# An encoder step on eight cores: the 64 sample rows go through TensorE as 128-column stationary operands, and their attention runs one place earlier

## The diff under test

Four things. The sample's buffers that serve as stationary operands (`FXs`, `F1s`, `hTs`) get 64 spare columns at the end, zeroed once, and a stationary operand of the sample is now 128 columns wide: its own 64 and the 64 of the next chunk. Rows 64 to 127 of the result are not read. In `pr` with li 0 it therefore waits for all of the sample's mixer output, and in `d` for the next chunk of `hs`. Second, in period 6, `pf` of subtile 3 goes before `pr` of subtile 0, the sample's `pf`, `so` and `pr` go one place ahead, the last before `pr` of subtile 3. Third, in ring B the pieces `mo0` and `mo1` come before the last down piece `d12` and no longer behind it. Fourth, `so` loads nothing ahead; the two loads of ring A that it triggered (the next tile's `in_v`, `in_c0`) are put after `pr` of subtile 3.

```diff
@@ -66,9 +66,7 @@
             sa += ["in_v"]
         sb += ["gu%d" % j for j in range(11)]
         if t < NT - 1:
-            sb += DN
-        if t + 1 == ST:
-            sb += ["mo0", "mo1"]
+            sb += DN[:5] + ["mo0", "mo1"] + DN[5:] if t + 1 == ST else DN
     return sa + DN[:4], sb + DN[4:]
 
 
@@ -413,7 +411,7 @@
         self.put("ss", t)
 
     def so(self):
-        self.piece["so"] = self.use("sv")
+        self.piece["so"] = self.use("sv", 0, 0)
         self.take("so")
         self.end(self.piece["so"], self.mark("so"))
         self.give("so", self.mark("so_copy"))
@@ -634,8 +632,11 @@
         d(3)
         self.zone, self.pairs = (range(4, 7), (4,)) if smp_f else (range(4, 8), (4, 6))
         pc = [use("vw0"), use("vw1")]
+        if smp:
+            self.pf(t, 3)
         self.pr(t, 0, 1, pc)
-        self.pf(t, 3)
+        if not smp:
+            self.pf(t, 3)
         d = down(1)
         d(5)
         if smp:
@@ -643,17 +644,19 @@
         self.pr(t, 1, 1, pc)
         d(6)
         self.xf(t, 0, 1)
+        if smp:
+            self.pf(t, 4)
         self.pr(t, 2, 1, pc)
+        if smp:
+            self.so()
         d(5)
         self.xf(t, 1, 1)
         if smp:
-            self.pf(t, 4)
+            self.pr(t, 4, 1, [use("mo0", 1), use("mo1", 1, 1)])
         self.pr(t, 3, 1, pc)
         if smp:
-            self.so()
+            self.ahead(0, self.piece["so"][1] + 2)
         d(6)
-        if smp:
-            self.pr(t, 4, 1, [use("mo0", 1), use("mo1", 1, 1)])
         self.zone, self.pairs = range(8), (0, 2, 4, 6)
 
 
@@ -771,10 +774,13 @@
         den = T("den", [128, 5, 4], F32)
         rdn = T("rdn", [128, 5, 4], F32)
         xs_sb = T("xs_sb", [64, D], F32)
-        FXs = T("FXs", [128, 8, 64], BF16)
+        FXs_w = T("FXs", [128, 576], BF16)
+        FXs = FXs_w[:, 0:512].rearrange("p (c t) -> p c t", c=8)
         F0s = T("F0s", [128, 8, 64], BF16)
-        F1s = T("F1s", [128, 8, 64], BF16)
-        hTs = T("hTs", [128, NKF, 64], BF16)
+        F1s_w = T("F1s", [128, 576], BF16)
+        F1s = F1s_w[:, 0:512].rearrange("p (c t) -> p c t", c=8)
+        hTs_w = T("hTs", [128, NKF * 64 + 64], BF16)
+        hTs = hTs_w[:, 0:NKF * 64].rearrange("p (c t) -> p c t", c=NKF)
         v_ln_s = T("v_ln_s", [64, 512], BF16)
         cxs = T("cxs", [128, 2, 34], F32)
         ps = st.enter_context(nc.psum_tensor("bank", [128, 4096], F32))
@@ -790,6 +796,10 @@
         qk_st = [flat(hT[:, 4 + 8 * n:12 + 8 * n, :]) for n in range(2)]
         vw_st = [flat(xbuf[1][:, 2 * n:2 * n + 2, :]).bitcast(BF16) for n in range(2)]
         KC = ((0, 4, 1, 5, 2, 6, 7, 3), tuple(range(8)))
+
+        def wide(buf, c):
+
+            return buf[:, c * 64:c * 64 + 128]
 
         def rows(j):
             return 64 if j == 4 else 128
@@ -844,7 +854,7 @@
                     for f in freed(u):
                         pe.wait_ge(*f)
                     for kc in range(8):
-                        i = e.matmul(b[0:rows(j), :], lhsT=x[:, kc, :], rhs=w[:, kc * 512:(kc + 1) * 512], start=kc == 0, stop=kc == 7)
+                        i = e.matmul(b, lhsT=x[:, kc, :] if j < 4 else wide(FXs_w, kc), rhs=w[:, kc * 512:(kc + 1) * 512], start=kc == 0, stop=kc == 7)
                     i.then_inc(sem["v"], 1)
 
                 elif k == "c":
@@ -885,7 +895,7 @@
                 elif k == "pr":
                     _, t, j, li = u
                     pcs = P.piece[u]
-                    src = FXs if j == 4 and li == 1 else mix_of(j)
+                    src = FXs_w if li == 1 else F1s_w
                     for hf in range(2):
                         b = bank(u + (hf,))
                         if pcs is None:
@@ -899,13 +909,14 @@
                             pe.wait_ge(*f)
                         if li == 1:
                             pe.wait_ge(*(at("so_copy") if j == 4 else at("pfeat", t, j)))
+                        if j == 4 and li == 0:
+                            pe.wait_ge(*at("smix_b", 3))
+                            pe.wait_ge(*at("smix_a", 3))
                         for n, kc in enumerate(KC[li]):
-                            if li == 0 and hf == 0:
-                                if j < 4:
-                                    pe.wait_ge(*at("mix_a" if kc < 4 else "mix_b", t, kc % 4))
-                                else:
-                                    pe.wait_ge(*at("smix_a" if kc < 4 else "smix_b", kc % 4))
-                            i = e.matmul(b[0:rows(j), :], lhsT=src[:, kc, :], rhs=w[:, kc * 512:(kc + 1) * 512], start=n == 0, stop=n == 7)
+                            if li == 0 and hf == 0 and j < 4:
+                                pe.wait_ge(*at("mix_a" if kc < 4 else "mix_b", t, kc % 4))
+                            i = e.matmul(b, lhsT=mix_of(j)[:, kc, :] if j < 4 else wide(src, kc), rhs=w[:, kc * 512:(kc + 1) * 512],
+                                         start=n == 0, stop=n == 7)
                         i.then_inc(sem["pr"], 1)
 
                 elif k == "xf":
@@ -984,12 +995,12 @@
                     for j in subs:
                         b = bank(("d", t, hf, j))
                         if j == 4:
-                            pe.wait_ge(*at("hs", kf))
+                            pe.wait_ge(*at("hs", min(kf + 1, NKF - 1)))
                         if kf == 0:
                             for f in freed(("d", t, hf, j)):
                                 pe.wait_ge(*f)
                         o = (kf % 8) * 512
-                        i = e.matmul(b[0:rows(j), :], lhsT=h_of(j)[:, kf, :], rhs=w[:, o:o + 512], start=kf == 0, stop=kf == NKF - 1)
+                        i = e.matmul(b, lhsT=h_of(j)[:, kf, :] if j < 4 else wide(hTs_w, kf), rhs=w[:, o:o + 512], start=kf == 0, stop=kf == NKF - 1)
                     i.then_inc(sem["d"], 1)
 
                 elif k == "mem":
@@ -1065,10 +1076,10 @@
                         for f in freed(("ss", g)):
                             pe.wait_ge(*f)
                         for h in range(4):
-                            b = bank(("ss", g), 2)[0:64, h * 256:(h + 1) * 256]
+                            b = bank(("ss", g), 2)[:, h * 256:(h + 1) * 256]
                             for dc in range(2):
                                 o = g * 2048 + (h * 2 + dc) * 256
-                                i = e.matmul(b, lhsT=FXs[:, h * 2 + dc, :], rhs=w[:, o:o + 256], start=dc == 0, stop=dc == 1)
+                                i = e.matmul(b, lhsT=wide(FXs_w, h * 2 + dc), rhs=w[:, o:o + 256], start=dc == 0, stop=dc == 1)
                         i.then_inc(sem["ss"], 1)
 
                 elif k == "so":
@@ -1485,6 +1496,8 @@
                                     channel_multiplier=1).then_inc(sem["const"], 1)
                     e.memset(mhalf[:], -0.5).then_inc(sem["const"], 1)
                     e.memset(halo_p[:], 0.0).then_inc(sem["const"], 1)
+                    for buf, n in ((FXs_w, 512), (F1s_w, 512), (hTs_w, NKF * 64)):
+                        e.memset(buf[:, n:n + 64], 0.0)
                     e.memset(ones[:], 1.0).then_inc(sem["const"], 1)
                     pool.wait_ge(*at("mhalf", 0))
```

## What the kernel has to compute

```python
def _layer(x, conv_prev, mem_k, mem_v, sgu_fn, ...):
    z = x @ w_in                                   # (b, s, 2560): u, v, gb, gc, xin of 512 each
    u, v, gb, gc, xin = split(z)
    v = _layernorm(v per head of 128)
    a_out = u * (masked w_s mixes v over 128 positions, + b_s)          # mixer A
    cx = gc * xin
    b_out = gb * (causal depthwise conv of width 3 over [conv_prev, cx])  # mixer B
    x = _layernorm(ALPHA * x + concat([a_out, b_out]) @ w_out)
    q = x @ w_q                                    # 4 heads of 256
    p = softmax(q @ mem_k.T * 256 ** -0.5)         # 256 memory tokens
    x = _layernorm(ALPHA * x + (p @ mem_v) @ w_mem_o)
    f = (silu(x @ w_gate) * (x @ w_up)) @ w_down   # 1024 -> 2816 -> 1024
    return _layernorm(ALPHA * x + f)

hp: x_prompt (8, 8192, 1024), memory keys and values projected from mem_prompt
hs: x_sample (16, 32, 1024), cached memory keys and values, cached conv rows
```

## Baseline

| what | value |
|---|---|
| time, median of 3 runs (lowest, highest) | 3422.66 us (3417.8, 3879.55) |
| the profiled execution's own time; its span on the slowest core | 3407.09 us; 3405.5 us |
| TensorE (PE) matmuls busy | 3276.0 us, 96% of the span, 16808 matmuls |
| VectorE (DVE), ScalarE (ACT), GpSimd (POOL) busy | 56%, 26%, 10% |
| chain that ended last | PE 86%, DMA 9%, DVE 2% |
| granted TensorE clock, mean of the slowest core | 0.978 |
| DMA | 601.45 MB, mean 177 GB/s |

### Its profile

One profiled execution on the slowest core, in us unless ns is written; L12 is line 12 of the kernel. 1 busy time (PEld: TensorE's weight loads), 2 busy tenths in 40 slices (PEclk: granted clock), 3 DMA queues, 4 the chain that ended last, 5 costly groups with the idle time before them and its releaser, 6 DMA issues.

```text
span 3405.5 us, 48420 instructions; the slowest of 8 cores (3366.7 to 3405.5 us)
## 1 busy us (share of the span) xinstructions
PE 3276.0 (96%) x16808; PEld 1537.0 (45%) x16808; DVE 1903.9 (56%) x3430; ACT 880.9 (26%) x1687; POOL 338.1 (10%) x355
## 2 busy tenths in 40 slices
PE   6897999999989999999999999999999999999998
PEld 2443444444444444444344444444444444444443
DVE  4454554655646466555465656655565665656463
ACT  1421322223122221322222223132322323232220
POOL 1111101101001010010000101000010100001000
PEclk9788999999999999999999999999999999999999
DMA  9799799478574845445346454545545354644443
GB/s 174 139 231 192 161 235 222 163 207 223 189 176 155 206 158 198 155 167 199 111 152 217 144 200 145 198 165 181 173 149 207 140 193 166 210 151 159 179 153 121
DMA packets 95741, 601.45 MB, mean 177 GB/s; under 512 B 10992, under 2 KB 13168, under 8 KB 35408
## 3 DMA queue, kind: packets, MB, share of 16 engines
q1 hardware_dynamic: 82272, 507.17, 42.5%
q0 software_dynamic: 11808, 87.17, 16.1%
q10 hardware_dynamic: 1424, 4.02, 0.4%
HBM read 620.58 MB, written 71.18 MB: 203 GB/s over the span
## 4 chain that ended last, share of the span: by engine, by line
PE 86%; DMA 9%; DVE 2%; issue 1%; POOL 1%; ACT 0%; DVEq 0%; SPq 0%; POOLq 0%; ACTq 0%
PE bank L971 33%; PE bank L992 17%; PE bank L865 12%; PE bank L908 12%; PE bank L951 6%; DMA ringA<-wpk 3%; PE bank L847 3%; DMA ringB<-wsc 2%; PE bank L920 1%; DMA wsc<-ringA 1%; DMA wsc<-ringB 1%; DMA ringB<-wpk 1%; PE bank L932 1%; POOL rs L1529 1%; DVE xbuf L1231 0%
## 5 line engine op out<-in xcount | busy, mean ns | idle before, releaser
L971 PE MATMUL bank<-feat,ringB 128*128 128x512 bf16 x5632 | 1259.5, 380 | 9.7 <-DMA ringB<-wpk 3.2
L971 PEld LDWEIGHTS bank<-feat,ringB 128*128 128x128 bf16 x5632 | 550.9, 98 | 677.6 <-issue 28.6
L992 PE MATMUL bank<-ringB,hT 128*128 128x512 bf16 x2696 | 615.8, 381 | 17.3 <-DMA ringB<-wsc 17.1
L1276 DVE TENSOR_TENSOR hT<-bank,scr 128x512 bf16<-128x512 f32 x352 | 238.4, 690 | 542.5 <-PE bank L971 333.7
L908 PE MATMUL bank<-ringA,F 128*128 128x512 bf16 x1984 | 456.1, 383 | 22.3 <-DMA ringA<-wpk 17.0
L865 PE MATMUL bank<-feat,ringA 128*128 128x512 bf16 x2048 | 473.0, 383 | 3.2 <-DMA ringA<-wpk 3.2
L1400 ACT ACTIVATE row<-xbuf 128x1024 bf16<-128x1024 f32 x128 | 135.3, 1057 | 1060.3 <-DVE xbuf L1247 1060.3
L992 PEld LDWEIGHTS bank<-ringB,hT 128*128 128x128 bf16 x2696 | 260.1, 98 | 328.6 <-issue 32.9
L1529 POOL TENSOR_TENSOR rs<-ve,mhalf 128x1 f32<-128x1 f32 (+1 forms) x130 | 186.0, 1431 | 1744.5 <-DVE ve L1238 1744.5
L865 PEld LDWEIGHTS bank<-feat,ringA 128*128 128x128 bf16 x2048 | 199.1, 99 | 235.2 <-issue 20.1
L908 PEld LDWEIGHTS bank<-ringA,F 128*128 128x128 bf16 x1984 | 192.4, 99 | 247.9 <-issue 39.6
(11 more groups left out here) (137 smaller groups left out, 2144.0 us busy)
## 6 DMA issues: line engine op xcount, KB each, us to landing
ringB<-wsc SPq DMA_DIRECT2D x205, 1024.0 KB, 6.1
ringA<-wsc SPq DMA_DIRECT2D x103, 1024.0 KB, 7.1
ringA<-fsc SPq DMA_DIRECT2D x62, 1024.0 KB, 10.4
ringB<-wpk POOLq DMA_DIRECT2D x34, 1024.0 KB, 15.6
xbuf<-x_prompt SPq DMA_DIRECT2D x64, 512.0 KB, 9.1
y_prompt<-xbuf SPq DMA_DIRECT2D x64, 512.0 KB, 3.1
ringA<-wpk POOLq DMA_DIRECT2D x22, 1024.0 KB, 20.5
ringB<-wsc SPq DMA_DIRECT2D x25, 768.0 KB, 6.0
```

The costliest lines, as they stand in the source:

```text
L971: i = e.matmul(b[:, :], lhsT=w[:, o:o + 128], rhs=FF[:, kc, :], start=kc == 0, stop=kc == 7)
L992: i = e.matmul(b[0:rows(j), :], lhsT=h_of(j)[:, kf, :], rhs=w[:, o:o + 512], start=kf == 0, stop=kf == NKF - 1)
L1276: e.tensor_tensor(out=hT[:, f, :], in0=bank(("gu", t, f, 1)), in1=sg[:, 0:512], op=ALU.mult).then_inc(sem["h"], 1)
```

## Timing with the edit

Change in run time: -0.45%.

The changed kernel takes 3398.25 us (median of 8 runs), the kernel before, in runs beside it, 3416.5 us. The ratio is 0.9955, 95% interval 0.994 to 0.997: 15 us less, between 10 and 20. The last three experiments have no ratio of times and are judged by their traces.

What follows compares the result with a forecast made beforehand. TensorE was taken to bound the kernel: 9 us from the down products' width plus some 13 us from the reordering, less 1 to 3 us for new waits, net about 20 us, giving 3401 us, range 3380 to 3420.

Steps and rivals of the forecast that it cites:

- the width of the sample's down products: Period 7: each 64-column sample product costs 0.2 us above a full one; wide, 44 products give back 9 us.
- the reordering: End of period 6: removes about two thirds of the time without a matmul and of the clock loss, some 13 us.
- new waits: Later loads of the next tile's first pieces and subtile 3's earlier transposes: 1 to 3 us set against the gain.
- 12.9 us in which TensorE ran nothing: End of period 6, 1410 to 1500 us: stretches without a matmul, 12.9 us, about two thirds to go.
- a clock below full speed: End of period 6: clock below 1.00 in four stretches, 6.8 us at most, about two thirds to go.
- The load of the sample's output pieces: End of period 6: most of the 12.9 us without a matmul; 11.73 us on the chain, held back by ring A loads.
- The wait of the sample's scores for a bank: End of period 6: score banks, with the sample's layer norm, make up the rest of the 12.9 us.
- The risk that was named: Next tile's first pieces, asked for some 7 us before use, could stall TensorE; 1 to 3 us left for new waits.
- the bad case: Late loads stall TensorE 11.7 us at each of two pieces, half clock behind, width saves nothing: about 3435 us.
- the sign: Whole kernel: net gain about 20 us; chances faster by over 2% 0.02, within 2% 0.96, slower by over 2% 0.02.

Runs made afterwards that it cites:

- The last three experiments: Changed kernel with narrow down products in twos; changed kernel with subtile 3's `pf` back; kernel before with ring A loads moved alone; no time ratios.

## Looking back

### Why the prediction was right, with one term too large

The forecast was 3401 us, about 20 us less; measured were 3398.25 us, and 15 us less by the ratio 0.9955 (0.994 to 0.997). That the time itself came out within 3 us is luck: beside the changed kernel the kernel before took 3416.5 us and not the 3422.66 that the forecast started from, which made up for the smaller gain. The range, 3380 to 3420, held the kernel before as well, so it is the terms of the sum that tell what was understood.

The change acts in two periods: period 6, at whose end the sample's attention runs, and period 7, with its gate, up and down products.

**The main cause is the width of the sample's down products: 9.6 us of the 16.1 that the way from the sample's first query product to its last down product loses.** The forecast put 9 us on them, from 2.09 us more for 25 products than for 20, a fifth of it for each sample product and so 0.2 us above a full one, times 44. It held: with only these 44 operands widened, the stretch of the sample's down products fell from 82.89 to 73.26 us, as with the whole change; with only them narrow again it was back at 82.89.

The price is not that of a narrow product but of a change of width. Issued in twos, with 22 changes there and back and not 44, the narrow products cost 4.8 us above the wide ones and not 9.7, again 0.22 a change. The rows show how. TensorE's products of the kernel before in period 7 (start us, us, what):

```profile
1619.58 1.03 PE L992 MATMUL bank<-ringB,hT 128*128 128x512 bf16 x4
1620.54 0.40 PE L992 MATMUL bank<-ringB,hTs 128*64 128x512 bf16 x1
1620.87 1.04 PE L992 MATMUL bank<-ringB,hT 128*128 128x512 bf16 x4
```

its weight loads:

```profile
1619.53 0.59 PEld L992 LDWEIGHTS bank<-ringB,hT 128*128 128x128 bf16 x4
1620.54 0.11 PEld L992 LDWEIGHTS bank<-ringB,hTs 128*64 128x64 bf16 x1 [0.42 <-issue]
1620.87 0.55 PEld L992 LDWEIGHTS bank<-ringB,hT 128*128 128x128 bf16 x4 [0.23 <-issue]
```

and the weight loads of the changed kernel:

```profile
1617.53 0.58 PEld L1003 LDWEIGHTS bank<-ringB,hT 128*128 128x128 bf16 x4
1618.24 0.10 PEld L1003 LDWEIGHTS bank<-ringB,hTs 128*128 128x128 bf16 x1
1618.45 0.75 PEld L1003 LDWEIGHTS bank<-ringB,hT 128*128 128x128 bf16 x4
```

Before, the sample's weights start at 1620.54, together with the product that needs them; the last full product had started at 1619.58 + 3 x 0.216 = 1620.23, so 0.31 us pass and not 0.216, and 0.33 until the next full one. After the change the same load starts at 1618.24, 0.21 us ahead of its product at 1618.45. At equal width a load runs while the product before it is under way; at a change of width it starts with its own product. The way there and back costs 0.31 + 0.33 - 2 x 0.216 = 0.21 us here, and 0.22 by the stretches. The columns of the operand and the rows of the result change together in every run, so which of the two brings the price is not separated. The Trainium skill, page "TensorEngine Tiling (Array Packing)", section Key Properties, says that changing the tiling mode drains TensorE. The Trainium skill's same page, section Available Configurations, lists 128x64 beside 128x128. The trace agrees in that the load is held back; that a 64-column operand puts TensorE into that mode, no row here shows. The Trainium skill's page "TensorE: Matmul & The Clock Gate", section "Step-by-step: what each phase is for", says that weight loads are pulled ahead of the matmuls in flight where row groups do not conflict or the load goes to a background buffer; the trace shows such a lead within one width only.

**The term that was too large is the reordering**: forecast 13 us less 1 to 3 for new waits, measured 5.8 (4.0 at the end of period 6, 1.8 behind it), or 6.4 with only the down products narrow again. The 13 us were two thirds of two things read on one core: 12.9 us in which TensorE ran nothing, and 6.8 us, at most, lost to a clock below full speed. The idle time is what failed: 9.1 us of it are left after the change, so that 3.8 went and not 8.6. The clock did what was forecast, on that core: by the same reading 1.7 us are left of the 6.8. Three things made the forecast too large.

- The load of the sample's output pieces (`mo0` and `mo1`, the weights of its memory output product) has 11.73 us on the chain that ended last, and the forecast took most of the idle time for it. TensorE waited for it 3.7 us on the core of the profile and 0 to 3.1 us on the other seven, as down products ran while the pieces were under way. With nothing but the next tile's two ring A loads moved out of their way, the end of period 6 fell from 65.9 to 63.1 us on the median core, and its spread over the cores from 5.6 us to 0.8.
- The wait of the sample's scores for a bank was to go with the rest. It did not: it was 3.4 us on the core of the profile and up to 4.4 on others, and the earlier transposes of subtile 3 moved it right behind the scores, as 4.8 us of waiting for the softmax. With the transposes put back it was at the scores again, up to 4.5 us, and the end of period 6 grew by 0.8 us only. A layer norm still stands last in front of period 7 as well: before it was the sample's (a wait of 1.2 us on the core of the profile, of 2.0 to 2.1 on the others), now it is that of subtile 3, with 2.1 us on every core.
- The sum was made from one core, and from its worst case. There the end of period 6 took 68.9 us, the longest of the eight; after the change that core took 61.7. On the median core TensorE was idle there for 11.3 us and not 12.9, and 9.1 after; the low clock cost 5.1 us at most, behind period 6 included, and 1.7 after. Which core has the long way changes from execution to execution: with only the down products wide it was core 7 with 69.8 us, and the core that the forecast read took 63.8.

The clock that came back gives most of the 1.8 us behind period 6: before, the first gate products ran at half the clock (granted 0.50 from 1479.0 to 1482.4 us). At the end of period 6 it still falls, to 0.93 in one stretch of the rows, at the end of the bank wait that remains: TensorE stood from 1432.5 to 1437.2 us, and the clock was 0.50 from 1437.0 to 1440.0.

TensorE's timeline of the kernel before at the first gate products (idle before and its releaser in brackets):

```profile
1479.55 0.59 PE L971 MATMUL bank<-feat,ringB 128*128 128x512 bf16 x1 [2.12 <-ACT F0s L1407]
1479.93 0.26 PE L973 MATMUL bank<-F0s,ringB 128*128 128x64 bf16 x1
1480.00 0.61 PE L971 MATMUL bank<-feat,ringB 128*128 128x512 bf16 x1
```

and of the changed one:

```profile
1479.07 0.38 PE L982 MATMUL bank<-feat,ringB 128*128 128x512 bf16 x1 [1.05 <-ACT F0s L1418]
1479.29 0.19 PE L984 MATMUL bank<-F0s,ringB 128*128 128x64 bf16 x1
1479.32 0.38 PE L982 MATMUL bank<-feat,ringB 128*128 128x512 bf16 x1
```

The wait in front is half as long, and a pair of products takes 0.25 us (1479.07 to 1479.32) and not 0.45. Six pairs ran slow before, from 1479.55 to 1482.40 us: 2.85 us and not 6 x 0.25, so some 1.4 us on this core; the median of the cores is 1.8 for the whole way to the first down product.

**The risk that was named did not come.** The next tile's first loads, asked for some 7 us before their use, were to cost 1 to 3 us, or much more in the bad case. The trace after shows no wait for them, on any core. With the narrow products gone and less idle time than before, nothing was left that could turn the sign.

That the remainder of the reordering, 1.2 us at the end of period 6 and the 1.8 us behind it, comes from the sample's layer norm no longer standing last was concluded from what the load move alone left over; that part was not run by itself.

### What to carry to other kernels

Where narrow and full stationary operands alternate in one stream of TensorE products, count the changes of width, not the narrow products: here each change there and back cost 0.22 us. Filling the operand to 128 columns with data whose result nobody reads (here the next chunk's) took that away, and the wide product cost no more than a full one, 0.216 us. A load's length on the chain is not the wait for it: read the wait in TensorE's own rows, and on every core, before it goes into a sum. When a wait for a PSUM bank is moved away, look for it at the next user of banks: here the sample's scores take all four banks of their zone, and the product behind them waited instead.

### What the hardware showed that was not expected

A weight load of 64 columns takes 0.11 us and one of 128 columns 0.10, and a run of sixteen narrow products took 3.64 us where sixteen wide ones take 3.62. The sample's mixer projection before and after:

```profile
1367.33 3.64 PE L908 MATMUL bank<-ringA,F1s 128*64 128x512 bf16 x16
1373.90 3.62 PE L918 MATMUL bank<-ringA,F1s 128*128 128x512 bf16 x16
```

Within a run narrow operands cost next to nothing. The price, 0.22 us, lies in the two borders of a run, whether it holds one product or two.
